# Feed-forward gate and up products by Strassen's seven block products, with weights in quarters

**Trace summary.** How to read it: one execution, slowest core, us unless ns; L and a number is a source line. 1 busy time by engine, 2 the same in 40 slices (tenths; PEclk the granted TensorE clock), 3 DMA queues, 4 the chain that set the end, 5 groups by cost and what they waited for, 6 DMA issues and landing times. The chain is left out here.

```text
span 3334.3 us, 59525 instructions
## 1 busy us (share of the span) xinstructions
PE 3153.7 (95%) x24518; PEld 2983.1 (89%) x24518; DVE 1742.9 (52%) x2565; ACT 750.0 (22%) x1281; POOL 963.1 (29%) x642
## 2 busy tenths in 40 slices
PE   7999999979999999999999978888999999999998
PEld 7989898959999999999999955556999999999997
DVE  4665656576444444346612268897164434444465
ACT  3111111122000000003300067776030000000042
POOL 5212222212332332223223323332223223223321
PEclk9999999989999999999999989999999999999999
DMA  3111111101111111111122456466111111111112
GB/s 105 46 46 46 40 46 47 35 32 45 45 48 46 44 44 50 44 58 34 50 96 90 154 195 225 173 217 218 47 42 47 48 44 44 50 44 44 51 45 72
DMA packets 74664, 241.37 MB, mean 72 GB/s; under 512 B 11138, under 2 KB 20354, under 8 KB 74114
## 3 DMA queue, kind: packets, MB, share of 16 engines
q1 hardware_dynamic: 66722, 214.85, 18.8%
q10 hardware_dynamic: 7776, 24.11, 1.9%
HBM read 212.59 MB, written 26.35 MB: 72 GB/s over the span
## 5 line engine op out<-in xcount | busy, mean ns | idle before, releaser
L1634 PE MATMUL psum<-xh,wh 128*128 128x352 f32 x4032 | 1326.7, 329 | 37.5 <-POOL wl L635 19.5
L1638 PE MATMUL psum<-xl,wh 128*128 128x352 f32 x4032 | 1303.7, 323 | 0.0
L1639 PE MATMUL psum<-xh,wl 128*128 128x352 f32 x4032 | 1303.3, 323 | 0.0
L1634 PEld LDWEIGHTS psum<-xh,wh 128*128 128x128 f32 x4032 | 765.7, 190 | 57.1 <-issue 36.4
L633 POOL CAST wh<-raw 128x1024 fp32r<-128x1024 f32 x220 | 240.2, 1092 | 1891.4 <-PE psum L1634 1882.7
L1638 PEld LDWEIGHTS psum<-xl,wh 128*128 128x128 f32 x4032 | 767.3, 190 | 2.1
L1639 PEld LDWEIGHTS psum<-xh,wl 128*128 128x128 f32 x4032 | 765.0, 190 | 0.0
L635 POOL TENSOR_TENSOR wl<-raw,wh 128x1024 fp32r<-128x1024 f32 x220 | 551.0, 2504 | 17.6
L1140 DVE TENSOR_TENSOR h<-h,psum 128x352 f32<-128x352 f32 x672 | 346.4, 520 | 331.2 <-PE psum L1639 330.9
L1634 PE MATMUL psum<-ah,wh 128*128 128x352 f32 x1248 | 412.3, 330 | 42.6 <-DVE h L1140 22.4
L1638 PE MATMUL psum<-al,wh 128*128 128x352 f32 x1248 | 407.8, 327 | 0.0
(11 more groups left out here) (205 smaller groups left out, 2887.3 us busy)
## 6 DMA issues: line engine op xcount, KB each, us to landing
raw<-in_wstream SPq DMA_DIRECT2D x220, 512.0 KB, 3.3
h<-in_kT_cache SPq DMA_DIRECT2D x64, 512.0 KB, 5.1
h<-in_v_cache SPq DMA_DIRECT2D x64, 512.0 KB, 5.2
h<-in_xT SPq DMA_DIRECT2D x3, 1408.0 KB, 11.5
out_kT_out<-work ACTq DMA_DIRECT2D x8, 528.0 KB, 2.7
out_vT_out<-work ACTq DMA_DIRECT2D x8, 528.0 KB, 2.7
qT_scratch<-work ACTq DMA_DIRECT2D x8, 528.0 KB, 2.7
h_scratch<-h SPq DMA_DIRECT2D x1, 4224.0 KB, 13.9
```

The costliest lines, as they stand in the source:

```text
L1634: ins = mm(out, wh[:, slot, ws], mh, start=first, stop=False)
L1638: mm(out, wh[:, slot, ws], ml, start=False, stop=False)
L1639: return mm(out, wl[:, slot, ws], mh, start=False, stop=last)
```

**Timings so far.**

| what | value |
|---|---|
| median of three runs | 3342.48 us |
| span of the profiled execution | 3334.3 us |
| TensorE matmul busy | 3153.7 us, 95% |
| VectorE busy | 1742.9 us, 52% |
| ScalarE busy | 750.0 us, 22% |
| GpSimd busy | 963.1 us, 29% |
| DMA, mean over the span | 72 GB/s |

**Reference program.**

```python
def rmsnorm(x, g):
    xf = x.astype(jnp.float32)
    y = xf * lax.rsqrt(jnp.mean(xf * xf, axis=-1, keepdims=True) + EPS)
    return y.astype(x.dtype) * g

def swiglu(xn, w_in, w_out):
    gu = xn @ w_in
    gate, up = gu[..., :D_FF], gu[..., D_FF:]
    return (jax.nn.silu(gate) * up) @ w_out
...
        h = h + swiglu(rmsnorm(h, g_ffn[layer]), w_ffn_in[layer], w_ffn_out[layer])
```

**Change tried.** In inner tiles 2 to 21, gate and up of the first two token groups are computed as a 2 x 2 by 2 x 2 block product (halves of the 1024 input features, gate and up, two token groups of 352) with seven block products in place of eight. The third group is computed as before. The four quarters of a tile's weights (128 x 512 each) and four sums and differences of them are split into high part and rest one by one, on GpSimd; `wh` and `wl` are used as four places of a quarter each. The sums of the activations (`sx`) are made once in each layer, by ScalarE and VectorE during the first two tiles, which are computed as before. A tile pair now has 132 matmuls per tile for gate and up, in place of 144, and its down projection comes inside the next round, between two parts of the first tile's products. The down slabs get a buffer of their own, `raw_d`. The order of the stream is changed on the host to fit. Cut to its core:

```diff
 N_A = HEADS_A * 4 + HEADS_A // 2 * 2
 N_F = FT * 3
+ROUNDS = FT // 2 - 1
+E_F = 4 + ROUNDS * 18 + 2
+QUART = 4 * P
 N_P = KT * 2
 N_KV = 16
 N_Q = 8
 N_O = 8
-BEFORE = N_A + N_F + N_P + N_KV + N_Q
-NSLAB = BEFORE + N_O + N_F + N_P
...
             return ap.bitcast(F32)
+
+        X1, GG, X2, X3, X4, GU = (bank[i][:, 0:GW] for i in (3, 4, 5, 0, 1, 2))
+        DOWN = (X3, X4, GU, bank[6][:, 0:GW], bank[7][:, 0:GW])
+        S1, S2, S3, S4 = range(4)
+
+        def s_block(s, part, k):
+            if s == S4:
+                return (xh, xl)[part][:, k, cols(1)]
+            return sx[:, s, part, k, :]
 
...
+            def slab_of_stream(width=SLAB):
+                return wstream[bass.ds(n.up() - 1, 1), :, 0:width].rearrange("o p c -> (o p) c")
 
...
+            def load_when(slot, ready):
+                sp.wait_ge(w_ready, ready)
+                sp.dma_start(raw[:, slot, :], slab_of_stream()).then_inc(landed[slot], 16)
+
+            def load_rounds():
+                layer = layers.up()
+                for i in turns(sp, ROUNDS, 1, n=(n, 6), made=(made, 18)):
+                    before = made.at()
+                    load_when(0, before - 1)
+                    load_when(1, before)
+                    if isinstance(i, int):
+                        sp.wait_ge(sx_done, 16 * layer - 4)
+                    sp.dma_start(raw_d, slab_of_stream()).then_inc(landed_d, 16)
+                    sp.wait_ge(w_ready, before + 3)
+                    sp.dma_start(raw_d, slab_of_stream()).then_inc(landed_d, 16)
+                    load_when(0, before + 8)
+                    load_when(1, before + 10)
+                    made.up(18)
 
...
+            def arrived(slot):
+                n.up()
+                pool.wait_ge(landed[slot], ((n.n - 1) // 2 + 1) * 16 + n.off * 8)
+
+            def divide(src, hi, lo):
+                i = made.up()
+                pool.sem_inc(split_go, 1)
+                nc.gpsimd.tensor_copy(hi, src).then_inc(split_hi, 1)
+                pool.wait_ge(split_hi, i)
+                nc.gpsimd.tensor_tensor(lo, src, flat(hi), ALU.subtract).then_inc(w_ready, 1)
 
             def parts(slot, hi, lo, width=SLAB):
-                i = n.up()
...
+            b11, b21 = raw[:, 0, 0:QUART], raw[:, 0, QUART:SLAB]
+            b12, b22 = raw[:, 1, 0:QUART], raw[:, 1, QUART:SLAB]
+
+            def quarter(src, s, used):
+                pool.wait_ge(w_used, used)
+                ring.up()
+                at = slice(s % 2 * QUART, (s % 2 + 1) * QUART)
+                divide(src, wh[:, s // 2, at], wl[:, s // 2, at])
+
+            def combine(out, a, b, op):
+                nc.gpsimd.tensor_tensor(out, a, b, op).then_inc(t_done, 1)
+                pool.wait_ge(t_done, tees.up())
+
+            def split_down(place, used):
+                pool.wait_ge(landed_d, 16 * downs.up())
+                pool.wait_ge(w_used, used)
+                ring.up()
+                divide(raw_d, wh[:, place, :], wl[:, place, :])
+
+            def quarters_first(u0, u1):
+
+                arrived(0)
+                quarter(b11, 0, u0)
+                arrived(1)
+                pool.wait_ge(w_ready, made.at())
+                combine(b11, b12, b11, ALU.subtract)
+                combine(zt[:, :], b11, b22, ALU.subtract)
+                quarter(zt[:, :], 1, u1)
+                pool.wait_ge(w_ready, made.at())
+                combine(zt[:, :], b21, zt[:, :], ALU.add)
+
+            def quarters_rest(used):
+                quarter(b12, 2, used[0])
+                pool.wait_ge(w_ready, made.at())
+                combine(b12, b22, b12, ALU.subtract)
+                quarter(b12, 3, used[1])
+                quarter(b11, 0, used[2])
+                quarter(b21, 1, used[3])
+                quarter(zt[:, :], 2, used[4])
+                quarter(b22, 3, used[5])
+
+            def split_rounds():
+                for i in turns(pool, ROUNDS, 1, n=(n, 4), ring=(ring, 18), made=(made, 18), downs=(downs, 2),
+                               tees=(tees, 8)):
+                    before = ring.at()
+                    first = isinstance(i, int)
+                    quarters_first(before if first else before - 2, before if first else before - 1)
+                    split_down(1, before + 1)
+                    split_down(0, before + 3)
+                    quarters_rest([before + u for u in (4, 4, 5, 5, 6, 7)])
+                    quarters_first(before + 8, before + 9)
+                    quarters_rest([before + u for u in range(10, 16)])
 
             def split_gates(unit):
                 for i, (kind, m) in enumerate(gate_slabs()):
...
+            def first_copied(first=False):
+
+                act.wait_ge(m1_done, copies.up())
+                if first:
+                    act.wait_ge(sx_done, blocks.at())
+                nc.scalar.activation(u2, X1, ACT.Copy).then_inc(m1_copied, 1)
...
+            def strassen(buf, before):
+
+                act.wait_ge(unit_free, before + 4)
+                silu(0)
+                act.wait_ge(unit_free, before + 5)
+                silu(2)
+                act.wait_ge(gate1_in, ones_in.up())
+                silu(1)
+                act.wait_ge(a_prod, prods.up())
+                hi_part(buf, 1)
+                act.wait_ge(a_prod, prods.up())
+                hi_part(buf, 0)
+                act.wait_ge(unit_free, before + 8)
+                hi_part(buf, 2)
+
             def ffn(gi, ready):
...
+            def s_sums(gi, k):
+
+                e, f, d = temps[k % 2]
+                low, high = gain[:, gi, k:k + 1], gain[:, gi, k + 4:k + 5]
+                dve.wait_ge(sx_in, e_in.up())
+                nc.vector.scalar_tensor_tensor(f, h[:, k + 4, cols(1)], high, e, ALU.mult, ALU.add).then_inc(sx_sum, 1)
+                dve.wait_ge(sx_sum, sums.up())
+                nc.vector.scalar_tensor_tensor(e, h[:, k, cols(0)], low, e, ALU.mult, ALU.subtract).then_inc(sx_sum, 1)
+                nc.vector.scalar_tensor_tensor(d, h[:, k, cols(0)], low, f, ALU.mult, ALU.subtract).then_inc(sx_sum, 1)
...
+            def s_last_block(gi):
+
+                done = blocks.at()
+                dve.wait_ge(sx_done, done)
+                for k in range(4):
+                    t = temps[0][k % G]
+                    if k == G:
+                        s_rest(S4, 0, temps[0][0])
+                        dve.wait_ge(sx_done, done + 1)
+                    did(nc.vector.tensor_tensor(t, flat(s_block(S2, 0, k)), flat(s_block(S2, 1, k)), ALU.add))
+                    nc.vector.scalar_tensor_tensor(t, h[:, k + 4, cols(0)], gain[:, gi, k + 4:k + 5], t, ALU.mult,
+                                                   ALU.add).then_inc(sx_sum, 1)
+                    sums.up()
+                for k in range(1, 4):
+                    s_rest(S4, k, temps[0][k % G])
...
+            def evacuated():
+                dve.wait_ge(unit_done, units.up())
+
+            def with_first():
+
+                evacuated()
+                dve.wait_ge(m1_copied, m1s.up())
+                nc.vector.tensor_tensor(u2, u2, X2, ALU.add).then_inc(unit_free, 1)
...
+            def strassen(buf):
+
+                dve.wait_ge(unit_free, units.at())
+                evacuated()
+                nc.vector.tensor_tensor(u3, u2, X3, ALU.add).then_inc(unit_free, 1)
+                dve.wait_ge(unit_free, units.at())
+                evacuated()
+                nc.vector.tensor_tensor(up_s[:, cols(1)], u3, X4, ALU.add).then_inc(unit_free, 1)
+                evacuated()
+                nc.vector.tensor_tensor(gate_s[:, cols(0)], X1, rstd[:, cols(0)], ALU.mult).then_inc(unit_free, 1)
+                evacuated()
+                nc.vector.tensor_tensor(gate_s[:, cols(2)], GG, rstd[:, cols(2)], ALU.mult).then_inc(unit_free, 1)
+                by_rstd(0)
+                evacuated()
+                nc.vector.tensor_tensor(gate_s[:, cols(1)], u2, X3, ALU.add).then_inc(unit_free, 1)
+                dve.wait_ge(unit_free, units.at())
+                nc.vector.tensor_tensor(gate_s[:, cols(1)], gate_s[:, cols(1)], rstd[:, cols(1)], ALU.mult)\
+                    .then_inc(gate1_in, 1)
+                by_rstd(2)
+                by_rstd(1)
+                times_gate(1)
+                evacuated()
+                nc.vector.tensor_tensor(up_s[:, cols(0)], u2, X4, ALU.add).then_inc(unit_free, 1)
+                dve.wait_ge(unit_free, units.at())
+                times_gate(0)
+                evacuated()
+                nc.vector.tensor_tensor(up_s[:, cols(2)], GU, gate_s[:, cols(2)], ALU.mult).then_inc(unit_free, 1)
+                a_rest(buf, 1)
+                a_rest(buf, 0)
+                a_rest(buf, 2)
+                dve.wait_ge(a_ready, his.at())
+
+            def add_down():
+                for u in range(KT * G):
+                    n, g = u // G, u % G
+                    evacuated()
```

(282 more changed lines are left out.)

29 lines of the change are left out of this document (12 added, 17 removed).

**Estimate beforehand.** GpSimd's chain was taken to bound each round: a floor of 67.2 us plus about 3 us, 1.6 us more than before, 32 us over 20 rounds, plus 10 us for layer starts, gave 3385 us, range 3320 to 3430 us.

**Effect.** Run time went up by 3.0%.

| | median | runs | range |
|---|---|---|---|
| before, same chip | 3344.28 us | 4 | 3335.77 to 3349.43 us |
| after | 3443.59 us | 4 | 3438.25 to 3446.34 us |

The changed kernel takes 1.030 times as long, with a 95% interval of 1.0284 to 1.0316: 99 us slower. The forecast was 3385 us, and its range ended at 3430 us.

What follows compares the result with a forecast made beforehand.

Steps and rivals of the forecast that it cites:

- What TensorE saves: Both feed-forward stages: 408 matmuls a round instead of 432, 64.8 us instead of 68.6 us; 76 us saved if nothing else came in.
- GpSimd's chain sets the round: From GU to the next first down slab: GpSimd needs 44.3 us, TensorE 41.9 us; so GpSimd sets the floor.
- an estimate of 3 us for gaps and for VectorE in the way: Each round: waits between some 21 small GpSimd instructions (1.5 us), loads and VectorE's interference lift 67.2 us to 70.2 us.
- Then both down slabs follow, 22.9 us: End of each round, after GpSimd's chain: both down slabs add 22.9 us, making a floor of 67.2 us.
- The start of a layer, forecast at 5 us: Before the first round: VectorE's block sums hold up the first down units by some 5 us per layer, 10 us.
- The sum: Whole kernel: rounds of 70.2 us, 1.6 us more than before, 32 us over 20 rounds, plus 10 us; 3385 us expected.

**Why the prediction had the sign right and the size wrong.**

The main cause: in each round of two inner tiles GpSimd must split sixteen quarters (128 x 512 of a tile's weights, or a sum of such) and make eight sums in an order that TensorE follows step by step, and from the point behind the second down slab where TensorE begins the up product of the third token group (GU), until the next round's first down slab is split, that chain takes 47.4 us where TensorE has 41.9 us of work. TensorE, which had no wait from 780 to 1450 us of the kernel before, waits 5.1 us in the round looked at, and a round takes 73.0 us instead of 68.6 us although it has 24 matmuls fewer. With the eight sums left out, and all else as it was, the kernel took 3298.25 us against 3443.59 us, a round 65.1 us, and TensorE did not wait.

- **What TensorE saves: right.** The forecast was 40 tiles times 12 matmuls times 0.159 us, 76 us. With GpSimd out of the way a round took 65.1 us, 3.5 us under the round before; the forecast was 3.8 us.
- **GpSimd's chain sets the round: right, and sized right.** The forecast built it from 12 quarters of 2.0 us, 7 sums of 1.37 us, two loads of 3.3 us, a slab of 3.5 us, 0.6 us of signals and an estimate of 3 us for gaps and for VectorE in the way: 47.3 us. Measured: 47.4 us. (Two more quarters are split while the two loads run, so that the pauses seen for loads are 3.9 us.) That the total met the forecast so closely is in part luck: the 3 us were not worked out from rows. In the round looked at, the sums with their pauses took 11.1 us in place of 9.6 us, the stretches with the loads 7.8 us in place of 6.6 us, and the quarters and the slab took 0.7 us more than forecast. The durations read off between two widths held (0.61 us for a cast, 1.29 us for a subtraction of 512 columns), and some sums were slower, as casts had been in the kernel before: 1.46 us in place of 1.29 us, while VectorE multiplied two tiles from SBUF. The Trainium skill, in "GPSIMD Engine Reference", section 1, says that GpSimd shares its SBUF interfaces with VectorE and that VectorE's instructions with two SBUF inputs contend for them; the trace agrees: the sum of 1.46 us ran beside such a product, which took 1.13 us there and 0.52 us where GpSimd stood idle.
- **"Then both down slabs follow, 22.9 us": this is the step that failed.** It prices the 144 matmuls of the down projection behind GpSimd's chain. It took TensorE's pace as given, 0.159 us a matmul, right behind a wait. The two slabs took 25.6 us from the moment the first was ready. After a wait of 3.5 us the granted clock read 0.50, the lower of its two levels (1.2 instead of 2.4 GHz), and in the round looked at 20 matmuls followed each other every 0.293 us. Filling the wait with matmuls whose result nobody reads kept the clock at 1.00, brought the two slabs to 23.7 us and the kernel from 3443.59 to 3415.94 us. So 1.9 us of a round are the clock. Of the other 0.8 us, 0.6 us are signals between the engines, which the forecast had in the chain: with the wait filled, 0.13 us from the slab's split to the first matmul, and 0.49 us from the first matmul of GU to the cast that overwrites the slab. The Trainium skill, in "TensorE: Matmul & The Clock Gate", section "Part 1: The HAM clock gate", gives 1.2 GHz as the state of an idle array and 2.4 GHz as that of a busy one; the trace agrees, with 0.50 after the wait and 1.00 before it.
- **The start of a layer, forecast at 5 us: too small by half.** The forecast had VectorE's block sums of the activations hold up the first down products, and TensorE did wait 4.9 us there. But they also held up the evacuation of the second tile's gate product (4.5 us), and the clock fell after both waits. Without the block sums the kernel took 3421.06 us, 22.5 us less, some 11 us per layer.
- **The sum.** A round of 73.0 us in place of 70.2 us is 2.8 us, over the nine rounds between the first and the last down slab of each of two layers 50 us; the start adds 12 us. Together 62 us, against a miss of 59 us. The range ended at 3430 us, 45 us above the forecast, without a term of its own for that; that a wait lowers the clock of what follows was in none of the forecast's terms.

**What to carry to other kernels.**

An operation taken off the busiest engine is worth nothing if the engine that prepares its operands then takes longer than it: add up the preparer's chain in order, with its waits for buffers and loads, and set it against the work of the consumer between the same two signals. Where the chain is longer by a few microseconds, price the wait and what it does to the clock of the matmuls behind it. What such a transformation prepares once (here the block sums of the activations) is not free for being done once: it cost some 11 us per layer, of the 38 us per layer that the saved matmuls were worth.

**What the runs showed of the hardware that was not expected.**

- A wait of TensorE can cost more than its own length: beside waits of 5.1 us in a round the low clock added 1.9 us on the mean. With 400 matmuls more, issued into the waits, the kernel became 27.7 us faster.
- With one sum of weights less per tile, the same wait of 2.2 us before the down products was followed by a granted clock of 0.50 in one round and of 1.00 in another of the same run; eight of 18 down pairs were slow. Waits of 3.2 to 3.6 us were followed by slow matmuls in all 18 later rounds of the changed kernel, but in 15 of 18 with the block sums left out: there three down pairs took 23.7 us, and the clock read 1.00 behind waits of 3.4, 3.3 and 3.6 us. A wait of such a length is priced as a chance, not as yes or no.
